# LoRA's products and V's transposition exchanged around the fourth update of an RWKV-7 scan

### Which function is being tuned?

```python
wl = w0 + einsum('btdr,drc->btdc', tanh(lw), w2)              # LoRA of the decay
decay = exp(-exp(-softplus(-wl) - 0.5))
a = sigmoid(a0 + einsum('btdr,drc->btdc', la, a2))            # LoRA of the rate
...
def step(s, inp):
    r_t, w_t, k_t, v_t, kk_t, a_t = inp
    sa = einsum('bhvk,bhk->bhv', s, kk_t)
    s = s * w_t[:, :, None, :] - sa[..., None] * (kk_t * a_t)[:, :, None, :] + v_t[..., None] * k_t[:, :, None, :]
    return s, einsum('bhvk,bhk->bhv', s, r_t)
```

### What does the change do?

In the scan's step on TensorE, LoRA's products of chunk n0 are issued between the fourth product and the fourth update of chunk n2, where V's transposition was, and V's transposition between the fourth update and the fifth product, where LoRA was. In the first step the transposition of the initial state stays right behind LoRA, now ahead of V's transposition. The orders of all other engines, the waits and the data are the same.

```diff
@@ -1278,13 +1278,13 @@
                     if 0 <= n2 < N:
                         product(n2, 4)
                     if 0 <= n0 < N:
-                        transpose_v(n0)
+                        lora(n0)
+                    if n0 == 0:
+                        first_state()
                     if 0 <= n2 < N:
                         update(n2, 4)
                     if 0 <= n0 < N:
-                        lora(n0)
-                    if n0 == 0:
-                        first_state()
+                        transpose_v(n0)
                     if 0 <= n2 < N:
                         product(n2, 5)
                         rhs_begin(n2)
```

### What does the profiler show before the change?

One profiled execution on the slowest core, in us unless ns is written; L12 is line 12 of the kernel. 1 busy time (PEld: TensorE's weight loads), 2 busy tenths in 40 slices (PEclk: granted clock), 3 DMA queues, 4 the chain that ended last, 5 costly groups with the idle time before them and its releaser, 6 DMA issues. The chain is left out here.

```text
span 1085.3 us, 31987 instructions
## 1 busy us (share of the span) xinstructions
PE 1005.1 (93%) x14375; PEld 907.3 (84%) x14375; DVE 641.6 (59%) x952; ACT 426.4 (39%) x708; POOL 409.3 (38%) x372
## 2 busy tenths in 40 slices
PE   5699999999999999994699999999999998899997
PEld 3399999999989888983699999999999997566685
DVE  5351059776457302245688888888888885546532
ACT  5361102100124332222355655666555665434311
POOL 8111112311205312322446555566676665512200
PEclk9699999999999999996699999999999999999999
DMA  9711422111122110000000000000000004421331
GB/s 356 268 37 62 178 84 79 40 39 39 39 83 81 42 39 1 1 1 11 1 4 4 4 4 4 4 4 5 4 4 4 4 4 159 135 109 35 121 117 59
DMA packets 30564, 61.46 MB, mean 57 GB/s; under 512 B 3368, under 2 KB 21972, under 8 KB 29276
## 3 DMA queue, kind: packets, MB, share of 16 engines
q1 hardware_dynamic: 30428, 59.42, 15.5%
HBM read 49.68 MB, written 9.73 MB: 55 GB/s over the span
## 5 line engine op out<-in xcount | busy, mean ns | idle before, releaser
L681 PE MATMUL ps<-input_rounded,weights_rounded 128*128 128x386 f32 x768 | 264.0, 344 | 4.1 <-DVE input_rest L788 2.8
L683 PE MATMUL ps<-input_rounded,weights_rest 128*128 128x386 f32 x768 | 260.7, 339 | 0.0
L682 PE MATMUL ps<-input_rest,weights_rounded 128*128 128x386 f32 x768 | 260.4, 339 | 0.0
L1464 POOL TENSOR_TENSOR arena<-arena,lvl 128x512 f32<-128x512 f32 x108 | 138.8, 1300 | 78.2 <-ACT arena L1372 46.4
L470 POOL TENSOR_TENSOR weights_rest<-arena,weights_rounded 128x2048 fp32r<-128x2048 f32 x16 | 75.8, 4737 | 211.2 <-ACT weights_rounded L515 211.2
L681 PEld LDWEIGHTS ps<-input_rounded,weights_rounded 128*128 128x128 f32 x768 | 145.1, 189 | 10.9 <-issue 7.5
L682 PEld LDWEIGHTS ps<-input_rest,weights_rounded 128*128 128x128 f32 x768 | 145.3, 189 | 0.5
L683 PEld LDWEIGHTS ps<-input_rounded,weights_rest 128*128 128x128 f32 x768 | 145.4, 189 | 0.0
L1157 PE MATMUL ps<-arena 64*64 64x64 f32 x2880 | 107.0, 225 | 18.1 <-issue 14.6
L1157 PEld LDWEIGHTS ps<-arena 64*64 64x64 f32 x2880 | 95.2, 138 | 23.8 <-issue 17.1
L1167 PE MATMUL ps<-arena 64*64 64x64 f32 x2880 | 104.9, 223 | 5.4 <-DVE arena L1595 4.1
(11 more groups left out here) (247 smaller groups left out, 1700.8 us busy)
## 6 DMA issues: line engine op xcount, KB each, us to landing
arena<-in_w_in SPq DMA_DIRECT2D x16, 1024.0 KB, 5.2
arena<-in_ada_w SPq DMA_DIRECT2D x7, 1024.0 KB, 5.3
mix_scratch<-zc SPq DMA_DIRECT2D x4, 1158.0 KB, 9.7
out<-arena SPq DMA_DIRECT2D x9, 512.0 KB, 2.6
zc<-in_x_sample SPq DMA_DIRECT2D x4, 1024.0 KB, 9.1
hT<-in_ada_w SPq DMA_DIRECT2D x4, 1024.0 KB, 12.1
zc<-in_w_out SPq DMA_DIRECT2D x4, 1024.0 KB, 8.6
arena<-in_x_sample SPq DMA_DIRECT2D x8, 512.0 KB, 3.7
```

What stands on the lines that cost most here:

```text
L681: pe.matmul(o, w_hi[:, k, cut], hi_of_h[:, k, cols_b], start=(k == 0), stop=False)
L682: pe.matmul(o, w_hi[:, k, cut], lo_of_h[k][:, cols_b], start=False, stop=False)
L683: last = pe.matmul(o, w_lo[:, k, cut], hi_of_h[:, k, cols_b], start=False, stop=(k == KT - 1))
L1464: pool.tensor_tensor(Um[l % 3], UT, lvl[:, l, :].unsqueeze(1).to_broadcast([P, 2 * PAIRS, C]), ALU.mult).then_inc(q_um[l], 1)
```

### What were the times without the change?

| | us |
|---|---|
| median of 3 runs (lowest, highest) | 1085.61 (1085.15, 1087.06) |
| the profiled execution | 1087.09 |
| its span in the profile | 1085.3 |
| TensorE busy | 1005.1 (93%) |
| VectorE busy | 641.6 (59%) |
| ScalarE busy | 426.4 (39%) |
| GpSimd busy | 409.3 (38%) |

### What was expected?

TensorE was taken to set the step, busy 20.43 of 21.10 us. Sixteen steps losing 0.57 us (9.1 us), less 1.4 us regained at the start, gave net +7.7 us: 1093 us, range 1086.5 to 1097.

### Did it help?

The kernel now needs 0.92% more time.

The changed kernel took 1095.88 us (median; 1095.63 to 1096.96) against 1086.03 us for the kernel before (now with a fourth execution), a ratio of 1.0092 with the 95% interval [1.0079, 1.0104]: 9.85 us slower. The profiled span grew from 1085.3 to 1095.2 us, at the same mean clock (0.97).

What follows compares the result with a forecast made beforehand.

Steps and rivals of the forecast that it cites:

- The fourth update 1.24 us late: TensorE's scan step: LoRA's products, 1.93 us, run ahead of the fourth update, which starts 1.24 us late.
- The wait for the copied keys: TensorE, ahead of the fourth update: LoRA must first wait until the keys are copied out of their banks, 0.2 us.
- TensorE filled by V's transposition, only 0.2 us late at the fifth product: TensorE, between fourth update and fifth product: V's transposition fills the time, leaving product five 0.2 us late.
- VectorE's fixed order delays biases, fifth factor and fifth update by 0.57 us: VectorE: late transposition of X and start of inverse hold back LoRA's biases; fifth factor and update lose 0.57 us.
- Behind the fifth update both engines shift together, 16 x 0.57 = 9.1 us: TensorE and VectorE after the fifth update: no slack before the next step; sixteen steps lose 0.57 us each, 9.1 us.
- Nothing behind the first update took the loss back: Rest of the step: no slack recovers the delay; the 0.66 us stall before product three ends VectorE's chain.
- The start gives back 1.4 us: First step, low clock: LoRA no longer stands behind V's transposition, and all engines wait for its biases; 1.4 us gained.

### Why was the prediction right, and what it left out?

**The outcome.** It said 1093 us, in a range of 1086.5 to 1097, slower with a chance of 0.83; measured were 1095.88 us, 9.85 us over the kernel before. The main cause: LoRA's 32 products (1.93 us) ahead of the fourth update start it 1.24 us late, where V's transposition (0.9 us) fitted into TensorE's wait for the factor. With half of LoRA moved behind the update again, and all else as changed, the kernel took 1085.23 us, all of the 9.85 us back.

**The fourth update 1.24 us late: right.** It was 1.94 us after the fourth product and is 3.18. The wait for the copied keys in it is 0.23 us, against 0.2 forecast. This wait is not the cause: it stayed in the kernel with half of LoRA moved, which was no slower than the original. Nor is V's transposition behind the update, which stayed there too.

**TensorE filled by V's transposition, only 0.2 us late at the fifth product: right.** 5.16 us instead of 4.95.

**VectorE's fixed order delays biases, fifth factor and fifth update by 0.57 us: right, measured 0.51, 0.50 and 0.51.** With the biases put ahead of the late transposition, into 1.8 us in which VectorE only waited, the kernel took 1091.62 us, and of the 15 steps from the third step's biases on, 8 took 22.5 us instead of 23.0. With the order of GpSimd's masks (which cut the levels out of the triangular matrix) changed so that VectorE's scan of the decays met none of them, the early steps, up to about 731 us, were still 0.52 us longer than before (22.70 against 22.18 us). So the delay through VectorE's order, without a longer scan, costs about 0.5 us a step.

**Behind the fifth update both engines shift together, 16 x 0.57 = 9.1 us: this step was incomplete.** Most of the early steps grew by 0.84 us (22.18 to 23.02), and GpSimd, which the forecast left out, accounts for the missing 0.32. Three of its masks wait for the begin of the inverse, which moved by 1.23 us while the scan of the decays moved only by 0.50, so the last of the three now starts 0.1 us ahead of the scan. The scan grew from 1.50 to 2.25 us. Its end stays 1.1 us behind the end of that mask in both kernels, so it moved with the masks: 1.25 us later. The 0.3 us that the first update had behind the first factor were used up: it now waits 0.25 us for that factor and starts 0.84 us later. The two delays are not added: the one through the masks is the longer and sets the step. With the scan clear of the masks at 1.26 us, the early steps were 0.32 us shorter. Nothing behind the first update took the loss back, as forecast: the wait ahead of the third product is 0.65 us before and 0.66 after.

In the later steps, from about 750 us on, the change added 0.57 us (22.46 to 23.03). There the collision was in the kernel before already. In these steps GpSimd also adds to what the other direction has written, which gives it two operations more, and the begin of the inverse waits 0.56 us for its mask; the three masks behind it are late, and the scan took 2.18 us before the change.

The Trainium skill's page "SBUF — State Buffer", section "SBUF: two separate sides", says that VectorE with two SBUF inputs and a GpSimd instruction that reads SBUF exclude each other for a whole instruction, and that the one that comes second waits. The traces agree, from both sides: the scan (two SBUF inputs) took 1.26 us alone and up to 2.25 us beside masks, and a mask issued while the scan ran took 1.73 us instead of 1.27, while the fifth factor, whose second input is in PSUM, took 0.67 us beside the masks.

**The start gives back 1.4 us: right at its place, and then lost in part.** The first biases came 1.56 us earlier. At the second step's biases the lead was 0.93 us, before any of the steps that hold both parts; where the rest went was not looked into.

**The sum, and some luck in it.** The sixteen steps that hold both parts cost 12.2 us, not 9.1. The first of them took 0.56 us of the lead. The other fifteen grew by 11.7 us (biases at 549.18 to 895.26 us, against 550.17 to 884.60): nine early ones by 8.2, six later ones by 3.5. Two of the early ones, from 641 to 688 us, grew by 1.1 to 1.2 us each; the cause of that stays open. Against the 12.2 us stand the 0.9 us left of the start, and 1.4 us by which the parts outside were shorter: 0.6 ahead of the scan, 0.8 behind its last biases. That leaves the 9.9 us by which the span grew. No term of the forecast stands for those 1.4 us, and why they are there was not tried; without them the time would have been about 1097 us, at the upper end of the range.

### What carries over to other kernels?

When two blocks are exchanged around a step of a recurrent chain, compare the length of each with the wait that it fills: 0.9 us of work fitted into the wait for the factor, 1.93 us did not. Then follow the delay on every in-order engine, also those that are half idle: an operation of VectorE with two SBUF inputs and one of GpSimd that reads SBUF, delayed by different amounts (here 0.50 and 1.23 us), can come to lie on top of each other. A longer operation is then the sign to look for, as the wait is counted in its duration (2.25 us instead of 1.26) and not as idle time. If a block must stand there, cut it: half of it in front and half behind took back the whole loss.

### What did the runs show that was not expected?

- How much an operation on VectorE grows beside GpSimd depends on when it is issued. Issued 0.1 us after a mask had started, the begin of the inverse took 1.70 us instead of 0.65, and the scan of the decays 2.25 instead of 1.26; issued in the middle of the second of three masks, the scan took 1.76 us and went ahead of the third, though that one was next in GpSimd's order.
- Exchanging two of GpSimd's masks, with no work added, cost the original kernel 7.7 us (1093.79 us), although GpSimd is busy for only 38% of the span.
- The same program had steps of two lengths, in each case with an operation of VectorE longer beside a mask: 22.18 us early and 22.46 us late in the original (the scan of the decays 1.50 and 2.18 us), 22.5 and 23.1 us in the kernel with the biases moved (the turning of the decays, right behind the first factor, 0.62 and 1.33 us).
